# Group norms in a recurrent layer stack: squares added by GpSimd ahead of the product with ones

**Profiler page.** How to read it: one execution, slowest core, us unless ns; L and a number is a source line. 1 busy time by engine, 2 the same in 40 slices (tenths; PEclk the granted TensorE clock), 3 DMA queues, 4 the chain that set the end, 5 groups by cost and what they waited for, 6 DMA issues and landing times.

```text
span 3572.3 us, 45011 instructions
## 1 busy us (share of the span) xinstructions
PE 3504.6 (98%) x18462; PEld 2912.5 (82%) x18462; DVE 2225.8 (62%) x2152; ACT 1597.9 (45%) x1764; POOL 589.7 (17%) x528
## 2 busy tenths in 40 slices
PE   7999999999999999999999999999999999999998
PEld 6777888888887777888888878888888888788886
DVE  5667646464655666646464658866576575775676
ACT  4555433333344555434343445633444444553553
POOL 1231000000000221000000001650000079540540
PEclk9999999999999999999999999999999999999999
DMA  6444555555555344555555544455444454345443
GB/s 208 142 153 160 181 188 187 188 189 188 187 183 190 133 165 150 184 187 188 188 188 188 199 177 165 179 188 186 156 143 153 164 183 174 140 154 188 161 159 140
DMA packets 89887, 618.45 MB, mean 173 GB/s; under 512 B 10256, under 2 KB 12560, under 8 KB 16496
## 3 DMA queue, kind: packets, MB, share of 16 engines
q1 hardware_dynamic: 83952, 601.99, 47.1%
q0 software_dynamic: 3168, 11.41, 1.0%
q10 hardware_dynamic: 2592, 2.55, 0.2%
HBM read 613.75 MB, written 2.10 MB: 172 GB/s over the span
## 4 chain that ended last, share of the span: by engine, by line
PE 90%; DVE 4%; ACT 2%; issue 1%; DMA 1%; POOL 1%; DVEq 0%; SPq 0%; ACTq 0%; POOLq 0%
PE ps L2272 27%; PE ps L2274 14%; PE ps L2230 7%; PE ps L2231 7%; PE ps L2232 7%; PE ps L2328 2%; PE ps L2685 2%; PE ps L2686 2%; PE ps L2687 2%; PE ps L2304 2%; PE ps L2305 1%; PE ps L2306 1%; DVE wlo L1374 1%; PE ps L2367 1%; PE ps L2369 1%
## 5 line engine op out<-in xcount | busy, mean ns | idle before, releaser
L2272 PE MATMUL ps<-act,whi 128*128 128x512 f32 x4384 | 1551.1, 396 | 1.9 <-DVE wlo L1367 1.8
L2274 PE MATMUL ps<-act,wlo 128*128 128x256 f32 x4384 | 1233.7, 281 | 0.0
L1367 DVE TENSOR_TENSOR wlo<-raw,whi 128x2048 fp32r<-128x2048 f32 x404 | 941.2, 2350 | 468.0 <-ACT whi L926 445.8
L2272 PEld LDWEIGHTS ps<-act,whi 128*128 128x128 f32 x4384 | 824.1, 188 | 202.8 <-issue 8.4
L926 ACT ACTIVATE whi<-raw 128x2048 fp32r<-128x2048 f32 x358 | 683.6, 1913 | 616.6 <-DMA raw<-in_w_down 309.9
L2274 PEld LDWEIGHTS ps<-act,wlo 128*128 128x128 f32 x4384 | 822.8, 188 | 0.5
L818 ACT ACTIVATE whi<-raw 128x2048 fp32r<-128x2048 f32 x212 | 404.4, 1913 | 279.0 <-DMA raw<-in_o_w_in 113.8
L1374 DVE TENSOR_TENSOR wlo<-raw,whi 128x2048 fp32r<-128x2048 f32 x166 | 393.4, 2374 | 160.4 <-ACT whi L818 160.4
L2230 PE MATMUL ps<-whi,act 128*128 128x512 f32 x1152 | 455.7, 396 | 0.0
L2231 PE MATMUL ps<-wlo,act 128*128 128x512 f32 x1152 | 455.2, 395 | 0.0
L2232 PE MATMUL ps<-whi,act 128*128 128x512 f32 x1152 | 455.1, 395 | 0.0
(11 more groups left out here) (393 smaller groups left out, 4502.8 us busy)
## 6 DMA issues: line engine op xcount, KB each, us to landing
raw<-in_w_up SPq DMA_DIRECT2D x128, 1024.0 KB, 4.8
raw<-in_w_down SPq DMA_DIRECT2D x128, 1024.0 KB, 4.8
raw<-in_o_w_in SPq DMA_DIRECT2D x80, 1024.0 KB, 4.8
raw<-in_e_w_in SPq DMA_DIRECT2D x64, 1024.0 KB, 4.8
raw<-in_w_in SPq DMA_DIRECT2D x60, 1024.0 KB, 4.8
raw<-in_w_o SPq DMA_DIRECT2D x32, 1024.0 KB, 4.8
raw<-in_e_w_out SPq DMA_DIRECT2D x32, 1024.0 KB, 4.8
raw<-in_o_w_out SPq DMA_DIRECT2D x32, 1024.0 KB, 4.8
```

Of the source, the lines that this page charges most:

```text
L1367: dve.tensor_tensor(wlo[:, slot, :], raw[:, slot, :], whi[:, slot, :].bitcast(F32), ALU.subtract).then_inc(sem("lo_ready"), 1)
L2272: pe.matmul(ps[:, b + f, :], whi[:, slot, w], a[:, kt, :, :].rearrange("p a t -> p (a t)"), start=(kt == 0), stop=False)
L2274: ins = pe.matmul(ps[:, b + f, S:2 * S], wlo[:, slot, w], a[:, kt, 0, :], start=False, stop=(kt == KT - 1))
```

**Timings so far.**

- time, median of 3 runs: 3571.8 us (3571.78 to 3574.59)
- the profiled execution: 3574.1 us, span 3572.3 us
- TensorE busy: 3504.6 us, 98%
- VectorE, ScalarE, GpSimd busy: 62%, 45%, 17%
- TensorE's share of the chain that ended last: 90%
- GpSimd busy from 2640 to 2760 us (mLSTM heads): 0.0 us
- GpSimd busy from 3040 to 3230 us (SSD groups 1 to 3): 92.1 us
- records of the sums on TensorE: 64 (`y_sums`) and 32 (`sums`)

**Computes.**

```python
def lru_mlstm_layer(...):
    ...
    h = mlstm_chunkwise(to_bhs(q), to_bhs(k), to_bhs(v), ig, lf)   # 4 heads of 512 features
    h = rmsnorm_2(jnp.transpose(h, (0, 2, 1, 3)), m_norm)          # mean of squares over 512
    ...
def ssd_layer(...):
    ...
    y = y.reshape(bn, s, D_INNER).astype(x.dtype) * jax.nn.silu(z)
    y = rmsnorm_2(y.reshape(bn, s, SSD_GROUPS, D_INNER // SSD_GROUPS),   # 8 groups of 512
                  gnorm.reshape(SSD_GROUPS, D_INNER // SSD_GROUPS)).reshape(bn, s, D_INNER)
    return y @ w_out
```

**Patch.** GpSimd adds the four tiles of squares in two steps, 128x512 and then 128x256, into `osum`; TensorE multiplies `osum` by the ones, one product where there were four. In an SSD stage the sum now stands behind `ssd_bases` on TensorE; in the two stages of output products it stands in the middle of the second weight tile where it stood behind the first. In `base_parts`, VectorE waits for GpSimd's reading of `squares` before it writes over them.

```diff
@@ -682,6 +682,13 @@
                     else:
                         ins.then_inc(done, 1)
 
+            def y_adds(g):
+
+                pool.wait_ge(sem("s_sq"), g + 1)
+                own.then(pool.tensor_tensor(squares[:, 0:2 * S], squares[:, 0:2 * S], squares[:, 2 * S:4 * S], ALU.add))
+                wait(pool, sem("s_ss"), g)
+                pool.tensor_tensor(osum[:, :], squares[:, 0:S], squares[:, S:2 * S], ALU.add).then_inc(sem("s_add"), 1)
+
             def gate_pair(n):
 
                 src, ft = conv_tiles(n)
@@ -792,6 +799,16 @@
                         if n:
                             gate_pair(n - 1)
                     gate_pair(9)
+                if s["kind"] == "ssd_out":
+                    y_adds(s["g"])
+                if s["kind"] == "e_mix":
+                    for h in range(M_H):
+                        pool.wait_ge(sem("m_sq"), h + 1)
+                        own.then(pool.tensor_tensor(squares[:, 0:2 * S], squares[:, 0:2 * S], squares[:, 2 * S:4 * S],
+                                                    ALU.add))
+                        wait(pool, sem("m_ss"), h)
+                        pool.tensor_tensor(osum[:, :], squares[:, 0:S], squares[:, S:2 * S], ALU.add
+                                           ).then_inc(sem("m_add"), 1)
                 if s["kind"] == "ssd":
                     g = s["g"]
                     conv_pair(10 + 2 * g)
@@ -799,6 +816,8 @@
                     gate_pair(10 + 2 * g)
                     gate_pair(11 + 2 * g)
                     for m in (2 * g, 2 * g + 1):
+                        if m % 2:
+                            y_adds(g)
                         pool.wait_ge(sem("z_sig"), m + 1)
                         pool.tensor_tensor(z_tiles(m), z_tiles(m), z_gate.rearrange("p (a t) -> p a t", a=2), ALU.mult
                                            ).then_inc(sem("z_out"), 1)
@@ -1387,6 +1406,7 @@
             def base_parts(g):
 
                 dve.wait_ge(sem("d_cols"), 1)
+                wait(dve, sem("s_add"), g)
                 dve.wait_ge(sem("s_cb"), g + 1)
                 own.sign(dve.tensor_tensor(rstdf[:, 0:512].rearrange("p (a t) -> p a t", a=2)[:, :, 0:P],
                                            ps[:, 4, 0:512].rearrange("p (a t) -> p a t", a=2)[:, :, 0:P],
@@ -2206,11 +2226,8 @@
 
             def y_sums(g):
 
-                pe.wait_ge(sem("s_sq"), g + 1)
-                for f in range(4):
-                    ins = pe.matmul(ps[:, 7, 0:S], ones[:, :], squares[:, f * S:f * S + S],
-                                    start=(f == 0), stop=(f == 3))
-                ins.then_inc(sem("s_ss"), 1)
+                pe.wait_ge(sem("s_add"), g + 1)
+                pe.matmul(ps[:, 7, 0:S], ones[:, :], osum[:, :], start=True, stop=True).then_inc(sem("s_ss"), 1)
 
             def block_products(s, p):
 
@@ -2230,9 +2247,9 @@
                             pe.matmul(ps[:, b + th, :], a_hi, hi, start=(kt == 0), stop=False)
                             pe.matmul(ps[:, b + th, :], a_hi, lo, start=False, stop=False)
                             ins = pe.matmul(ps[:, b + th, :], a_lo, hi, start=False, stop=(kt == KT - 1))
+                        if s.get("ssd_end") and p == 0 and n == 1 and i == 1:
+                            y_sums(s["ssd_end"])
                     ins.then_inc(sem("multiplied"), 1)
-                    if s.get("ssd_end") and p == 0 and n == 0:
-                        y_sums(s["ssd_end"])
                     if s.get("turn_next") and p and n == 0:
                         pe.wait_ge(sem("evacuated"), s["G0"] + 2 * p)
                         turn_raw(2 * p - 2, T["x_low"])
@@ -2667,11 +2684,8 @@
 
                     def sums(h):
 
-                        pe.wait_ge(sem("m_sq"), h + 1)
-                        for f in range(4):
-                            ins = pe.matmul(ps[:, 6, 0:S], ones[:, :], squares[:, f * S:f * S + S],
-                                            start=(f == 0), stop=(f == 3))
-                        ins.then_inc(sem("m_ss"), 1)
+                        pe.wait_ge(sem("m_add"), h + 1)
+                        pe.matmul(ps[:, 6, 0:S], ones[:, :], osum[:, :], start=True, stop=True).then_inc(sem("m_ss"), 1)
 
                     def block_part(u, b, n, hi_of, lo_of):
 
@@ -2730,9 +2744,9 @@
                 if k == "ssd":
                     g = s["g"]
                     products(s, 0, 0, act0)
+                    ssd_bases(g)
                     if g % 4:
                         y_sums(g - 1)
-                    ssd_bases(g)
                     products(s, 0, 1, act0)
                     decay_rows(g, 0)
                     products(s, 1, 0, act0)
@@ -2764,9 +2778,9 @@
                                 pe.matmul(ps[:, b + th, :], a_hi, hi, start=(first and a == 0), stop=False)
                                 pe.matmul(ps[:, b + th, :], a_hi, lo, start=False, stop=False)
                                 ins = pe.matmul(ps[:, b + th, :], a_lo, hi, start=False, stop=(last and a == 3))
+                            if i == 1 and a == 1:
+                                y_sums(g - 1)
                         ins.then_inc(sem("multiplied"), 1)
-                        if i == 0:
-                            y_sums(g - 1)
                         if i == 1:
                             ssd_bases(g)
                         if i == 3:
```

**Outcome.** Run time stayed within half a per cent, down by 0.24%.

| | before | changed |
|---|---|---|
| median, 13 runs each | 3574.7 us (3571.78 to 3576.21) | 3565.87 us (3563.1 to 3569.12) |
| ratio to before | | 0.9976, 95% interval 0.9968 to 0.9984 |
| profiled execution, span | 3572.3 us | 3563.4 us |
| TensorE busy | 3504.6 us | 3489.7 us |
| GpSimd busy | 589.7 us | 625.9 us |

The change makes the kernel 8.8 us faster, 0.24%, where 17 us were forecast. TensorE's busy time fell by 14.9 us; 6.0 us of that came back as idle time.

What follows compares the result with a forecast made beforehand. TensorE was taken to bound the kernel, busy 98% of the span. Eleven sums saving 14.2 us, plus 3 us in stage 1, less 0.5 us, made about 17 us: 3555 us, range 3550.5 to 3562.

Steps and rivals of the forecast that it cites:

- TensorE bounds, and a sum saves 1.29 us: TensorE, busy 98% of the span: each sum drops from eight records to two, saving 1.29 us, 14.2 us for eleven sums.
- The additions on GpSimd take 2.8 us, up to 4.5, and in the usual SSD stage nobody waits: Usual SSD stage: two GpSimd additions take 2.8 us, up to 4.5 beside VectorE; TensorE asks 5.1 us after the squares.
- Stage 1 gains 3 us, since the bases fill the wait for the squares: SSD stage 1: bases move into TensorE's 6.76 us wait; the sum starts about 2.8 us later but is short; 3 us gained.
- The first output stage may lose up to 1.5 us to a wait for the normed result: Output products: the sum moves to mid second weight tile, the fourth needs the normed result; may cost up to 1.5 us.
- What the heads gained is kept: mLSTM heads: still more room than the usual SSD stage and GpSimd idle, so their 1.29 us per sum counts in full.
- The strongest way to a slower end: All eight SSD stages: late GpSimd additions make TensorE wait 3 us more each, about 3579 us; slower by over 0.2%: 0.05.

**Why the prediction was right in its direction and wrong in its size.**

The forecast was 3555 us, 17 us faster; measured were 3565.87 us, 8.8 us faster (ratio 0.9976, 0.9968 to 0.9984). The forecast set out from 3571.8 us, the median of three runs before; thirteen gave 3574.7 us. So 2.9 us of the distance to 3555 us come from the starting point, and about 8 us from the saving.

- **TensorE bounds, and a sum saves 1.29 us** by going from eight records to two. Right: each of the four mLSTM heads moved the following products ahead by 1.3 us, 5.2 us in all, and GpSimd's additions there, 1.30 and 0.74 us, were done long before TensorE asked. The sums of SSD stages 2, 3, 5 and 6 gave 1.2 to 1.3 us each.
- **The additions on GpSimd take 2.8 us, up to 4.5, and in the usual SSD stage nobody waits.** The second half held: in stages 2, 3, 5 and 6 TensorE did not wait for the sum, though in stage 2 with 0.15 us to spare. The size was off: the two took 3.6 to 4.9 us in six of the eight groups. The forecast halved a mean that mixed undisturbed with blocked executions. Halving fits the undisturbed ones, 1.3 us for 128x512 and 0.74 us for 128x256; the blocked ones of 128x256 took 2.67 us and ended 0.6 us after VectorE's split (its subtraction that makes `wlo`).
- **Stage 1 gains 3 us, since the bases fill the wait for the squares.** This step failed. The bases did move into the wait, but behind them TensorE waited 5.71 us more, 3.7 us of that for the additions, where 2.8 us were counted: at the first weight product the stage had gained 1.7 us. The step also left out the clock. Before the change, 1.2 GHz (granted 0.50) lay over 5.99 us of TensorE's work, the sum and the bases; in the changed kernel, with the bases ahead of the second wait, it lay over the first 4.2 us of weight products, and by the end of these another 2.0 us were lost. Stage 1 lost 0.3 us in all. The additions started at 3050.42 and would have ended, by the undisturbed 1.3 and 0.74 us, about 1.5 us earlier than they did (an estimate).
- **The first output stage may lose up to 1.5 us to a wait for the normed result.** This step failed in its mechanism. The wait was not for the normed result but at the sum itself, 2.85 us, in the middle of a tile of products; the forecast named no wait there. The squares were there 2.2 us before TensorE asked, and the two additions took 4.8 us. The stage lost 1.0 us, where its sum less 0.5 us had been counted as a gain of 0.8 us.
- **What the heads gained is kept.** This was taken for granted; 2.1 us of it were gone between the heads and stage 1, ahead of the first SSD addition. Of these, 1.1 us went in TensorE's transposes behind a wait of 3.5 us that both kernels have: the granted clock was 0.50 over 5.7 us of them in the changed kernel, and 0.66 in the mean over 5 us of them before. The rest went around two waits for VectorE, 0.29 and 0.36 us, that the kernel before does not have. Why either came was not tried.
- **The strongest way to a slower end**, TensorE waiting in all eight SSD stages, named the right cause, with the wrong reach: it waited in two.

The main cause of the missing half is that TensorE waits for GpSimd's additions where the squares come late: 5.71 us in stage 1 and 2.85 us in the first output stage. These two places fell short of the forecast by 3.3 and 1.8 us; 2.1 us more were lost between the heads and stage 1, and 0.8 us ahead of stage 3's sum, where TensorE waited 0.71 us for a split of VectorE. With the additions left out of the SSD groups the kernel took 3556.5 us, which is the forecast 17 us and a little more; with them run but not awaited by TensorE, 3557.85 us. With four products and no additions in those two groups alone it took 3559.5 us, against 3565.87 us of the change. And with no SSD product saved at all, only the later place and the heads, it took 3567.13 us, not to be told from the change.

**What to carry to other kernels.**

Work handed from the bounding engine to an idle one is paid in latency wherever the operand comes late: look at each place for the time between the operand and its use, and change only those with slack. Here six of eight groups had it (one of them 0.05 us), and with four products kept in the other two the kernel was 15.4 us faster and not 8.8. Look also at what will stand behind a long wait: moving the bases ahead of it put the weight products at 1.2 GHz in their place, which cost 2.0 us. Take the length of the handed-over operation from executions with the same neighbour engine at work, and not by scaling a mean.

**What the runs showed of the hardware that was not expected.**

An addition of GpSimd and a split of VectorE, which subtracts two tiles in SBUF, take turns. In the five SSD groups where a split of 2.29 us was due when GpSimd's first addition ended, the second, 0.74 us by itself, took 2.66 to 2.68 us and ended 0.6 us after the split; the split had in turn been held by the first addition, and is recorded with 2.56 to 3.38 us. With the split held back by a semaphore the same addition took 0.72 us. The Trainium skill, "SBUF — State Buffer", section "SBUF: two separate sides", states this as an exclusive lock on a port pair, held for a whole instruction and applying to a VectorE operation with two SBUF inputs against a GpSimd operation that reads SBUF; this trace agrees, with 2.67 us against 0.74 us.
